# Gating and scaling of the own tokens around y's root: order of the u gates, width of y's scaling, place of the last spatial products

**Trace summary.** How to read it: one execution, slowest core, us unless ns; L and a number is a source line. 1 busy time by engine, 2 the same in 40 slices (tenths; PEclk the granted TensorE clock), 3 DMA queues, 4 the chain that set the end, 5 groups by cost and what they waited for, 6 DMA issues and landing times.

```text
span 787.4 us, 14568 instructions; the slowest of 8 cores (783.6 to 787.4 us)
## 1 busy us (share of the span) xinstructions
PE 717.8 (91%) x4883; PEld 662.7 (84%) x4883; DVE 526.5 (67%) x994; ACT 374.5 (48%) x550; POOL 230.5 (29%) x213
## 2 busy tenths in 40 slices
PE   2796669999999999999899999899999999999994
PEld 1356569898898899899888798889999899999993
DVE  2553965875886785865656875489787886665443
ACT  3236483374284283365274632445544764544430
POOL 0013293292192191244035576550000000000001
PEclk9897789999999999999999999989999999999998
DMA  7961313223133131230321335616533565445511
GB/s 208 340 240 55 120 38 113 75 87 135 59 104 109 58 104 54 81 135 2 111 104 54 108 107 138 231 61 215 189 134 115 206 218 203 153 149 165 179 63 54
DMA packets 19289, 99.86 MB, mean 127 GB/s; under 512 B 2192, under 2 KB 4496, under 8 KB 11408
## 3 DMA queue, kind: packets, MB, share of 16 engines
q1 hardware_dynamic: 18928, 98.40, 37.2%
q10 hardware_dynamic: 288, 0.53, 0.2%
HBM read 97.86 MB, written 1.06 MB: 126 GB/s over the span
## 4 chain that ended last, share of the span: by engine, by line
PE 72%; DVE 11%; issue 8%; ACT 4%; DMA 2%; SPq 1%; POOL 1%; DVEq 1%; ACTq 0%; POOLq 0%
PE banks L1582 53%; PE banks L1736 3%; PE bank L1582 3%; PE banks L1714 2%; DMA ada_raw<-ada_first 2%; PE bank L1629 2%; PE banks L1665 1%; DVE acc L1133 1%; DVE dt_p L1009 1%; PE banks L1834 1%; PE banks L1770 1%; PE banks L1793 1%; PE bank L1654 1%; DVE adasum L1111 1%; ACT acc L695 1%
## 5 line engine op out<-in xcount | busy, mean ns | idle before, releaser
L1133 DVE SCALAR_TENSOR_TENSOR acc<-banks,vecs_sb,acc 128x384 f32<-128x384 f32 (+2 forms) x186 | 105.5, 568 | 82.2 <-ACT acc L695 72.0
L1582 PE MATMUL banks<-h_hi,wx_hi 128*128 128x388 f32 (+1 forms) x400 | 141.4, 353 | 15.1 <-DVE wx_lo L1119 7.4
L1582 PE MATMUL banks<-h_lo,wx_hi 128*128 128x388 f32 (+1 forms) x400 | 136.6, 342 | 0.0
L1582 PE MATMUL banks<-h_hi,wx_lo 128*128 128x388 f32 (+1 forms) x400 | 136.6, 342 | 0.0
L620 ACT ACTIVATE w_hi<-raw 128x2048 fp32r<-128x2048 f32 (+1 forms) x59 | 103.9, 1763 | 31.8 <-PE banks L1582 16.3
L572 POOL TENSOR_TENSOR w_lo<-raw,w_hi 128x512 fp32r<-128x512 f32 x60 | 86.1, 1467 | 98.6 <-ACT w_hi L620 98.6
L1119 DVE TENSOR_TENSOR w_lo<-raw,w_hi 128x2048 fp32r<-128x2048 f32 (+1 forms) x44 | 89.7, 2044 | 16.6 <-ACT w_hi L620 16.6
L1582 PEld LDWEIGHTS banks<-h_hi,wx_hi 128*128 128x128 f32 x400 | 80.9, 202 | 16.8 <-issue 16.3
L695 ACT ACTIVATE acc<-banks,vecs_sb 128x384 f32<-128x384 f32 (+2 forms) x62 | 38.9, 630 | 108.4 <-PE banks L1582 108.3
L1582 PE MATMUL banks<-h_hi,w_hi 128*128 128x258 f32 x304 | 86.4, 284 | 3.0 <-DVE acc L1550 1.9
L1582 PE MATMUL banks<-h_lo,w_hi 128*128 128x258 f32 x304 | 86.0, 283 | 0.0
(11 more groups left out here) (331 smaller groups left out, 1774.7 us busy)
## 6 DMA issues: line engine op xcount, KB each, us to landing
raw<-units SPq DMA_DIRECT2D x48, 1024.0 KB, 5.5
raw<-units SPq DMA_DIRECT2D x32, 512.0 KB, 3.7
raw<-units SPq DMA_DIRECT2D x16, 704.0 KB, 4.2
ada_raw<-ada_first SPq DMA_DIRECT2D x8, 1024.0 KB, 20.4
x_raw<-x_pre SPq DMA_DIRECT2D x4, 1552.0 KB, 7.8
own_x<-x_own SPq DMA_DIRECT2D x1, 1048.0 KB, 4.9
x_raw<-x_near SPq DMA_DIRECT2D x1, 1040.0 KB, 15.0
x<-x_own SPq DMA_DIRECT2D x1, 1032.0 KB, 12.5
```

What stands on the lines that cost most here:

```text
L1133: ins = V.scalar_tensor_tensor(out=a[:, 0:t], in0=bank[q % 3][:, lo:lo + t], scalar=vec("cw", 12 * (2 - back) + j), in1=a[:, 0:t], op0=ALU ...
L1582: ins = T.matmul(out, w, a, start=first and n == 0, stop=last and n == 2)
```

**Starting point.**

- time before, median of 3 runs: 793.75 us (793.36 to 793.9)
- the profiled execution: 788.99 us
- its span, slowest core: 787.4 us
- PE busy: 717.8 us (91%)
- DVE busy: 526.5 us (67%)
- ACT busy: 374.5 us (48%)
- share of PE in the chain that ended last: 72% (DVE 11%, issue 8%, ACT 4%)

**Task.**

```python
y = y.reshape(bsz, s, SSD_GROUPS, gw) * jax.nn.silu(z...)            # gate of y
y = rmsnorm(y, ssd_norm_g.reshape(SSD_GROUPS, gw))                   # two groups of 512 columns, one root each
u, v = jnp.split(jax.nn.gelu(gm, approximate=False), 2, axis=-1)
v = rmsnorm(v, v_norm_g)...
sv = jnp.einsum("hts,bcshd->bcthd", ws_c, v) + bs.T[:, :, None]      # spatial product, 8 heads
g_out = rmsnorm(u * sv, gm_out_g)                                    # gate of u
out = jnp.concatenate([y, g_out], axis=-1) @ w_out
```

**Patch.** Two of the u gates move from behind y's root to ahead of it, and the next two from behind y's scaling to ahead of it. y is scaled by one VectorE operation for each half (128 x 4 x 258) in place of four, and the high parts wait for their half. The low parts of y are made in two groups of four, with gates 4 and 5 between them. Spatial products 4 and 5 move from behind u tile o = 22 to behind o = 23, and 6 and 7 from behind o = 23 to behind the first unit of the output projection.

```diff
-SPATIAL_AT = (18, 20, 22, 23)
+SPATIAL_AT = (18, 20, 23)
...
             def high_y(ks):
                 for k in ks:
-                    act.wait_ge(yn_ok, k + 1)
+                    act.wait_ge(yn_ok, k // (KD // 2) + 1)
                     A.activation(y_hi[:, k, :], z_sb[:, k, :], ACT.Copy, scale=vec("sn", k)).then_inc(yhi_ok, 1)
...
                 gate_y(k)
+            gate_u(0)
+            gate_u(1)
+            dve.wait_ge(g_ok, 2)
             dve.wait_ge(s_mm, KD)
             rstd([(bank[5][:, 0:OT], ms[:, 0:OT], rt[:, 0:OT], rst[:, 0:OT]),
                   (bank[6][:, 0:OT], ms2[:], rt2[:], rst2[:, 0:OT])], GROUP_D)
-            gate_u(0)
-            gate_u(1)
-            for k in range(KD):
-                V.tensor_tensor(z_sb[:, k, :], z_sb[:, k, :], (rst if k < KD // 2 else rst2)[:, 0:OT], ALU.mult
-                                ).then_inc(yn_ok, 1)
             gate_u(2)
             gate_u(3)
-            for k in range(KD):
+            for half, root in enumerate((rst, rst2)):
+                y = z_sb[:, half * KD // 2:(half + 1) * KD // 2, :]
+                V.tensor_tensor(y, y, root[:, 0:OT].unsqueeze(1).broadcast_to([P, KD // 2, OT]), ALU.mult).then_inc(yn_ok, 1)
+            for k in range(KD // 2):
                 low_y(k)
             gate_u(4)
             gate_u(5)
+            for k in range(KD // 2, KD):
+                low_y(k)
             gate_u(6)
             gate_u(7)
             for k in range(1, ADDED + 1):
...
                 if half == "y":
                     ins.then_inc(w_used, 1)
+                if u == 0:
+                    spatial(KD - 2)
+                    spatial(KD - 1)
```

**Outcome.** New time over old: 1.0059, so slower.

| | before | after |
|---|---|---|
| median, 6 runs each | 793.83 us (793.26 to 797.44) | 799.5 us (798.15 to 799.72) |
| ratio | | 1.0059, 95% interval 1.0032 to 1.0086 |
| spans of the eight cores in the profiled run | 783.6 to 787.4 us, mean 786.2 | 789.3 to 798.0 us, mean 793.6 |
| mean granted clock of the cores | 0.959 to 0.967 | 0.943 to 0.960 |

The change made the kernel slower by 0.6%.

The account below looks back on a forecast made before the run. PE was taken to set the end: old wait and slow clock cost 3.94 + 1.22 + 2.08 = 7.2 us, of which about 3 remained as gain after a new 3.4 us wait, giving 790.8 us, range 787.8 to 794.4.

Parts of the forecast that it names:

- The old wait: PE's 3.94 us at spatial products 2 and 3, costing about 7.2 us with its slow clock; claimed to go.
- the 522 us that were forecast: When PE was to reach the output projection: near 522 us, not 531, 1.7 of it spatial products that only move.
- The wait at the sum of g's squares: New PE wait of some 3.4 us, wanting the sum at 533.5 us while VectorE ends the last added square at 537.
- 3 us of the gain: What was to remain at the sum of g's squares: about 3 us of the 7.2.
- gate 6, forecast to start near 530 us as before: VectorE's gate after spatial products 6 and 7, which follow the output projection's first unit; start claimed near 530 us.
- The start of the output projection: PE reaches it near 522 us; ScalarE's last gelus were to hold it until about 523.
- The clock behind each wait: Output projection's first unit counted at full speed, 5.9 us; clock loss behind the new 3.4 us wait only a counter-case.
- the way to the other side: Strongest counter-case: the new 3.4 us wait lowers the clock (3.3 us), VectorE's stragglers return, 795 us; slower given 0.10.

**Why the prediction was wrong.**

It forecast a gain of 3 us (790.8 us, from 787.8 to 794.4 us) and the kernel took 799.5 us against 793.8 us.

**The main cause.** Spatial products 6 and 7 had stood ahead of the output projection. The change put them behind its first unit, and there they start the chain that PE needs next: gate 6, gate 7, the added squares, a weight split, the sum of g's squares. PE then waits 3.4 us at that sum, on every core. Moved alone in the kernel before, these products lengthened cores that ran at a mean clock of 0.955 or more from 785.1 to 789.5 us. Put back ahead of the output projection, with all the rest of the change kept, they shortened such cores to 782.0 us, 3.1 us under the kernel before, and on a second chip cores 0 to 3 from 793.1 us (changed) to 787.0 us (789.6 us before). The stretch from the first spatial product to the end of the sum of g's squares says it without any choice of cores: 41.0 us before, 44.7 changed, 45.2 with the move alone, 37.8 with the move undone. The rest of the change is a gain; this one move turned it into a loss.

**The old wait goes: right.** PE no longer stands 3.9 us at spatial products 2 and 3, its clock stays at 1.00 up to the gap ahead of the output projection, and it has done all u tiles near the 522 us that were forecast (520.7 us on core 7).

**The wait at the sum of g's squares: right in size.** It was forecast at 3.4 us and measured 3.4 us. It was read as a price that left 3 us of the gain. The size was right, the place in time was not: gate 6, forecast to start near 530 us as before, started at 533.98 us, 5.5 us later than on the same core before. PE came as much later, so the wait kept its size. It was avoidable within this very change: PE idles just before the output projection anyway, and 1.7 us of spatial work fits in that gap at no cost: with the products put back there the output projection starts 25.6 us after the first spatial product, as it does in the changed kernel. Moved behind it, the work stands on PE's path, and VectorE, which needs its result, stood idle for 8.2 us.

**The start of the output projection: the step that failed first.** The prediction let ScalarE's last gelus hold PE for about a microsecond, from 522 to 523. PE was free at 520.7 us (core 7) and started at 524.5: 3.8 us. Two gates came before y's scaling, one with an operation of 1.57 us where its like takes 0.43; the scaling itself was two operations of together 3.47 us, the first 2.33 and the second 1.22. ScalarE's eight high parts of y began at 518.1, and the last gelu, behind them and behind a weight split of 1.9 us, ended at 524.04. Narrow scaling does not shorten the wait: with eight operations in place of two it was 3.0 + 0.8 us, and the half clock behind it lasted about 10 us in place of 7.

**The clock behind each wait: put at nothing in the sum, and it came twice.** The prediction named it as the way to the other side, once, at 3.3 us, for 795 us; its sum ran the first unit at full speed and had no term for it. Behind the first wait the first 48 matmuls of the output projection took 8.55 us in place of 5.89, at 0.50, the lower level of 1.2 GHz; behind the second the sum took 2.92 us in place of 1.31. Where the second wait was cut to 1.4 us, by one weight split put behind the last added square, its matmuls ran at full speed (1.03 us for four, 1.93 us at half clock).

These steps account for the stretch. The forecast left a gain of 3.0 us at the sum; the output projection started 2.8 us later than it allowed, and half clock cost 2.7 us behind the first wait and 1.6 us behind the second. That makes a loss of 4.1 us; measured were 4.2 us on core 7, from whose rows the terms are, and 3.7 us as the mean of the eight cores (44.7 against 41.0).

**A third level of the clock: not thought of.** Between 549 and 680 us each core of the changed kernel stood at a granted clock of 0.81 for 34 to 47 us in three pieces, 43.5 us on average, while PE was busy without a gap. The profile of the kernel before shows none of it. From two cores of one run a matmul takes 133.9 ns at 0.81 and 121.1 ns at 1.00, so 43.5 us at 0.81 are worth about 4.2 us, an estimate. The loss adds up so, as the mean over the cores of both profiled runs: PE reaches the first spatial product 1.3 us sooner than before, ahead of all that the change touches, and the sum of g's squares ends 2.4 us later, which is the 3.7 us above; 5.0 us come behind the sum, some 4.2 from this clock and the rest, as far as the rows tell, from half clock. Together that is 7.4 us of mean span, 793.6 against 786.2. The medians of the slowest core lie 5.7 us apart; the profiled execution of the kernel before, 788.99 us, was itself 4.8 us shorter than its median.

The Trainium skill, "TensorE: Matmul & The Clock Gate", Part 1, in its notes under "Seeing it yourself", tells of a peak-current limiter that takes a whole die to 13/16 of the clock once a third core of it runs dense matmuls. The level agrees with the 0.81 of the rows. That it follows from dense matmuls on three cores does not: all eight cores of the kernel before are busy at 91% and show none of it in their profiled run, and where it came on the other chips it sometimes took two cores of a die and left the other two.

**What stays open.** Whether the second wait brings the 0.81 on. On one chip, spans with a mean clock under 0.905 made up 22 of 48 and 8 of 40 in the two kernels with the wait of 3.4 us, against 6 of 152 in the kernel before, 0 of 80 with the products put back and 4 of 80 with the wait cut to 1.4 us. On the other chip it was the other way round: 0 of 48 in the changed kernel and 4 of 48, all in one run, with the products put back. There the level appeared at 536 to 540 us without such a wait too, and two cores of the changed kernel's own profiled run show it already near 290 us, ahead of the change's place. It makes the loss larger; it is not needed for it, since the 3.7 us up to the end of the sum are lost before the level appears, and spared cores lose 4.5 us by the move alone.

**What to carry to other kernels.**

When PE waits for another engine's result, look for work of its own that fits the gap and starts the next chain early; work moved out of a gap onto the busy path costs twice, its own time and the delay of whatever it feeds. Before moving the producer of a long chain behind a unit of PE's work, add up that chain from the rows and compare it with the work that PE has left until it needs the end. A long wait of PE costs more than its length: the half clock behind it was worth 1.6 to 2.7 us here.

**What the runs showed of the hardware.**

- In the changed kernel's profile the wait of 3.8 us was followed by a granted clock of 0.50 on all eight cores and that of 3.4 us on seven; one of 1.4 us (a weight split put behind the last added square) on none. But with the last two spatial products put back ahead of the output projection, waits of 0.8, 0.2 and 0.8 us with twelve small matmuls between them, 1.8 us in all, were followed by it on six cores of one chip and on all eight of another. Six matmuls took 2.92 us against 1.31, 48 took 8.55 us against 5.89.
- Some VectorE operations took 1.1 us longer than others of their shape: a gate's product 1.57 against 0.43 us, a scaling of one tile 1.53 against 0.41, one of four tiles 2.33 against 1.22. It was not by chance: the product of gate 2, the first gate behind y's root, took 1.57 to 1.60 us on every core in all six profiles of the changed kernel and its variants. What causes it was not looked into.
- The granted clock also stood at 0.81, in stretches of 6 to some 160 us, in some kernels and chips and not in others. It cost 10.6% of a matmul's time, not 19%: 133.9 against 121.1 ns.
- In the profile of the kernel with the last two products put back, on the first of the two chips of the experiments, cores 6 and 7 stood at it from about 96 to 258 us, but for some short stretches at 0.50, far ahead of anything that the change touches, while the other two cores of their die did not show it. They took 797.8 and 796.2 us, the other six 778.9 to 786.5 us.
